# First differential pair projected in two token halves; the last pair's out-projection from step 2

## The diff under test

- Between the layers, `FirstPair` takes the place of `Modulation`. Tiles are finished in the order `SEQ`, so that the upper half of the tokens is complete with the fifth tile. The out-projection multiplies the upper half of its columns first; the h of the upper half of the tokens takes their weights' place once the last tile's first half product is done. q, k and v of that half are projected while the last tile goes through its chain, and k and q of the lower half behind it, in the same block; v of the lower half follows in `differential`. Packing and the distances of the bias table start in the block before as well.
- In `differential`'s last pair the early out-projection is given to steps 2 to 8 instead of 4 to 8; of tile 0 all rows' products of both halves go by weight row. The copies of the weights' high parts are made in steps 1 and 2, and the subtractions for the low parts are done by GpSimd instead of VectorE.
- The first two row tiles and the gate of each out-projection are loaded at the end of the attention block. In `stick_breaking`'s last pair the sums of the modulation (ada) are made four steps earlier.

```diff
+class FirstPair:
+    GROUPS = ((0, 1), (1, 1), (2, 1), (1, 0), (0, 0), (2, 0))
+    BANKS = (0, 1, 4, 3, 2, 5)
...
+    def hi(self, act, half, k):
+        m = self.m
+        self.turned_in(act, half, k)
+        self.nc.scalar.activation(m["h_hi"][:, k, self.cols(half)], m["y"][:, k, self.cols(half)], ACT.Identity,
+                                  bias=m["add_col"][1][:, k:k + 1],
+                                  scale=m["mul_col"][1][:, k:k + 1]).then_inc(self.hi_done, 1)
+
+    def lo(self, dve, half, k):
+        m, v = self.m, self.nc.vector
+        self.turned_in(dve, half, k)
+        h32 = m["h32"][k % 2][:, 0:HALF]
+        v.tensor_scalar(h32, m["y"][:, k, self.cols(half)], m["mul_col"][1][:, k:k + 1], m["add_col"][1][:, k:k + 1],
+                        ALU.mult, ALU.add).then_inc(self.full_done, 1)
+        dve.wait_ge(self.full_done, self.unit(half, k))
+        dve.wait_ge(self.hi_done, self.unit(half, k))
+        v.tensor_tensor(m["h_lo"][:, k, self.cols(half)], h32, m["h_hi"][:, k, self.cols(half)].bitcast(F32),
+                        ALU.subtract).then_inc(self.lo_done, 1)
+
+    def project(self, pe, half, kinds, ks):
+        m = self.m
+        for k in ks:
+            pe.wait_ge(self.hi_done, self.unit(half, k))
+            pe.wait_ge(self.lo_done, self.unit(half, k))
+            for kind in kinds:
...
+                for part, (w, h) in enumerate(((w_hi, "h_hi"), (w_hi, "h_lo"), (w_lo, "h_hi"))):
+                    mm = self.nc.tensor.matmul(bank[:, :], w[:, k, :], m[h][:, k, self.cols(half)],
+                                               start=(k == 0 and part == 0), stop=(k == KT - 1 and part == MULS - 1))
...
 class OutProjection:
+    SEQ = (0, 1, 2, 4, 3, 5, 6, 7)
...
+    def early_units(self):
+        rows = range(KT - 1)
+        for t in range(AHEAD):
+            high = [(t, h, k, part) for h in range(2) for k in rows for part in (0, 2)]
+            low = [(t, h, k, 1) for h in range(2) for k in rows] if t >= 2 else []
+            if self.layer == 0:
+                yield from sorted(high + low, key=lambda u: (u[1], u[3] == 1))
+            elif t == 0:
+                yield from sorted(high, key=lambda u: (u[2], u[1]))
+            else:
+                yield from high + low
...
 def stick_breaking
-    LAST_ADA_AT = {s: k for k, s in enumerate(range(7, 15))}
-    LAST_ADA_GROUP = 5
-    GATES_AT = 18
+    LAST_ADA_AT = {s: k for k, s in enumerate(range(3, 11))}
+    LAST_ADA_GROUP = 3
+    GATES_AT = 14
...
 def differential
-    OUT_HI_AT = {1: (0, 1), 2: (2, 3, 4, 5), 3: (6, 7)}
+    OUT_HI_AT = {1: (0, 1), 2: (2, 3, 4, 5, 6, 7)}
     OUT_LO_AT = {2 + k // 2: (k, k + 1) for k in range(0, KT, 2)}
-    EARLY_AT = {4: 0, 5: 1, 6: 2, 7: 3}
-    MULTIPLY = shares(outp.EARLY, [0] * 4 + [14, 28, 28, 42, 28])
+    EARLY_AT = {1: 0, 2: 1, 3: 2, 6: 3}
+    MULTIPLY = shares(outp.EARLY, [0] * 2 + [28, 28, 14, 14, 14, 28, 14])
...
-            proj.multiply(pe, 0, 0, 6 * GROUP, modulation)
+            first.project(pe, 0, (2,), range(KT))
+            first.packed(pe)
...
-                    for k in () if project else OUT_LO_AT.get(s, ()):      # VectorE
-                        outp.weights_lo(dve, k)
+                    for k in () if project else OUT_LO_AT.get(s, ()):      # GpSimd
+                        outp.weights_lo(pool, k)
...
 def project_out, TensorE
+            for j in range(FRESH):
+                for i in range(2):
+                    multiply(j, i)
+                    if j and first:
+                        turn(2 * (j - 1) + i)
+            if not first:
+                return
+            turn(6)
+            pe.wait_ge(scaled, 2 * (BEFORE + 6) + 2)
+            first.project(pe, 1, (0, 1), range(4))
+            pe.wait_ge(left_kept, 7)
+            pe.wait_ge(right_kept, 7)
+            first.project(pe, 1, (2,), range(4))
+            first.project(pe, 1, (0, 1, 2), range(4, 5))
+            turn(7)
+            first.project(pe, 1, (0, 1, 2), range(5, KT))
+            pe.wait_ge(scaled, 2 * (BEFORE + 7) + 2)
+            first.project(pe, 0, (1,), range(KT))
+            first.project(pe, 0, (0,), range(KT))
...
 def project_out, VectorE, end of its queue
+            finish(6)
+            keep_right(4)
+            renormalise(6)
+            for k in range(4):
+                first.lo(dve, 1, k)
+            keep_right(5)
+            keep_right(6)
+            finish(7)
+            first.lo(dve, 1, 4)
+            renormalise(7)
+            first.lo(dve, 1, 5)
+            keep_right(7)
+            for k in range(6, KT):
+                first.lo(dve, 1, k)
+            for k in range(KT):
+                first.lo(dve, 0, k)
+            for n in range(4):
+                first.pack_lo(dve, 1, n, n - 1)
+            for n in range(2, 4):
+                first.pack_lo(dve, 0, n, n + 1)
```

More of the change, by code:

```diff
@@ L178, in trunk @@
         sems[name] = [nc.alloc_semaphore(f"o_{name}{slot}") for slot in range(2)]
[L179 to L182, removed]
+    outp = [OutProjection(nc, m, sb, 0, (6, 7, 4, 5, 2, 3, 0, 1), sems)]
+    outp.append(OutProjection(nc, m, sb, 1, tuple(range(NT)), sems, outp[0]))
+    proj[1].unloaded = 16
+    first = FirstPair(nc, m, sb, proj[1], outp[0], sems, w_in[1])
+    stick_breaking(nc, m, pro, proj[0], outp[0], w_out[0], w_ada, x, gate_rows)
+    project_out(nc, m, sb, sems, 0, outp[0], x, x1, first)
+    differential(nc, m, pro, proj[1], outp[1], w_out[1], first, x1, gate_rows)
+    project_out(nc, m, sb, sems, 1, outp[1], x1, out, None)
 class Prologue:
@@ L672, in split_lo, with multiply @@
                              self.m["w_hi"][s][:, :, :].bitcast(F32), ALU.subtract).then_inc(self.lo_done, 1)
-    def multiply(self, pe, pair, first, last, modulation=None, freed=None):
+    def multiply(self, pe, pair, first, last, freed=None):
         m, nc = self.m, self.nc
@@ L811, in __init__ @@
+class OutProjection:
+    SEQ = (0, 1, 2, 4, 3, 5, 6, 7)
+    def __init__(self, nc, m, sb, layer, order, sems, before=None):
+        self.nc, self.m, self.layer, self.order, self.sems = nc, m, layer, order, sems
+        self.xt = [sb(f"o{layer}_x{s}", [P, D], F32, 128 + 4 * s) for s in range(2)]
+        self.gate = sb(f"o{layer}_gate", [P, D], F32, 144)
         self.parked = [sb(f"o{layer}_parked{t}", [P, D], F32, 96 + 4 * t) for t in range(AHEAD)]
@@ L815, in __init__ @@
         self.bank = m["pm"][6:8]
-        self.low_end = sb(f"o{layer}_low_end", [P, P], F32R, 144)
+        self.low_end = sb(f"o{layer}_low_end", [P, P], F32R, 148)
+        self.units = list(self.early_units())
+        assert len(self.units) == self.EARLY
+        self.units += self.late_units()
+        assert len(self.units) == self.ALL
+        groups = [(n >= self.EARLY, t, h) for n, (t, h, _, _) in enumerate(self.units)]
+        self.begins = {groups.index(g) for g in set(groups)}
+        self.ends = {len(groups) - 1 - groups[::-1].index(g) for g in set(groups)}
         if before:
@@ L840, in tokens, with load_rows, load_gate @@
         return slice(self.order[t] * P, self.order[t] * P + P)
+    def load_rows(self, sp, source):
+        for n in range(2):
+            sp.dma_start(self.xt[n][:, :], source[self.tokens(self.SEQ[n]), :]).then_inc(self.sems["x_loaded"][n], 16)
+    def load_gate(self, sp, gate_rows):
+        sp.dma_start(self.gate[:, :], gate_rows[self.layer:self.layer + 1, :].broadcast_to([P, D])
+                     ).then_inc(self.sems["gate_loaded"], 16)
     def load_weights(self, sp, w_out, freed=None):
@@ L869, with late_units @@
     SECOND = (2, 3, 0, 1)
[L871 to L885, removed]
+    def early_units(self):
[7 more added lines that the diff above has]
+                yield from sorted(high, key=lambda u: (u[2], u[1]))
+            else:
+                yield from high + low
+    def late_units(self):
+        for t in self.SECOND:
+            for h in range(2):
+                if t < 2:
+                    yield from ((t, h, k, 1) for k in range(KT - 1))
+                yield from ((t, h, KT - 1, part) for part in range(MULS))
     def early(self, t, h):
@@ L988, in multiply @@
             bank = self.late_bank(t)[h] if n >= self.EARLY else self.bank[h]
-            mm = self.nc.tensor.matmul(bank[:, :], y, w[:, k, h * HALF:(h + 1) * HALF], start=(i == 0),
-                                       stop=(i == size - 1))
-            if i == size - 1:
+            mm = self.nc.tensor.matmul(bank[:, :], y, w[:, k, h * HALF:(h + 1) * HALF], start=begins, stop=ends)
+            if ends:
                 mm.then_inc(signal, 1)
@@ L1007, in ended @@
     def ended(self, multiplies, late):
[L1009 to L1017, removed]
+        return [[self.units[n][:2] for n in range(f, l) if n in self.ends and (n >= self.EARLY) == late]
+                for f, l in multiplies]
 def halves(f, l):
@@ L1609, in _, with differential @@
             pair(PAIRS - 1, False)
[L1611 removed]
```

(227 more changed lines are left out.)

231 lines of the change are left out of this document (135 added, 96 removed).

## The computation

```python
cond = jax.nn.silu(c)
for i in range(DEPTH):                       # DEPTH = 2
    ada = cond @ w_ada[i] + b_ada[i]
    shift, scale, gate = jnp.split(ada[:, None, :], 3, axis=-1)
    h = rms_norm(x, g_pre[i]) * (1.0 + scale) + shift
    u = h @ w_in[i]                          # 1024 -> 4096: q, k, v and z
    mix_in, z = u[..., :3 * BRANCH_WIDTH], u[..., 3 * BRANCH_WIDTH:]
    y = stick_breaking_attention(mix_in) if i % 2 == 0 else diff_attention(mix_in, ...)
    y = (y * jax.nn.silu(z)) @ w_out[i]
    x = x + gate * rms_norm(y, g_post[i])
```

## The kernel as it stood

| | us |
|---|---|
| median of three runs | 1507.83 |
| the profiled execution's own time | 1509.28 |
| its span | 1507.5 |
| PE (TensorE) busy | 1386.4 (92%) |
| DVE (VectorE) busy | 1015.1 (67%) |
| ACT (ScalarE) busy | 905.6 (60%) |
| POOL (GpSimd) busy | 307.7 (20%) |
| one projection matmul, 128x512 (L701), mean | 0.407 |
| one weight split on GpSimd, 128x1024 (L671), mean | 2.387 |

### One profiled run, no edit

The page is one execution under the profiler, slowest core; times in us unless marked ns, Lnnn a source line. Parts: engine busy times, 40 slices in busy tenths (PEclk is TensorE's granted clock), DMA queues, the critical chain, the costliest instruction groups (busy, mean ns, idle before and its releaser), DMA issues. The chain is left out here.

```text
span 1507.5 us, 23392 instructions
## 1 busy us (share of the span) xinstructions
PE 1386.4 (92%) x7206; PEld 1139.0 (76%) x7206; DVE 1015.1 (67%) x1851; ACT 905.6 (60%) x1766; POOL 307.7 (20%) x248
## 2 busy tenths in 40 slices
PE   6889999999999999979896999999999999995888
PEld 3568888787878787867685778787787888784776
DVE  4557878787878797878568465656565665656435
ACT  3546656665656566774355375767675766766432
POOL 2013223232323232321000122222222213210000
PEclk8989999999999999999897999999999999997999
DMA  9111111121212120230052111000001000030014
GB/s 342 40 35 57 56 57 57 49 63 49 63 42 70 30 81 21 70 119 28 24 180 84 42 29 43 28 28 28 28 28 42 28 28 28 28 105 21 1 70 167
DMA packets 88590, 89.88 MB, mean 60 GB/s; under 512 B 3065, under 2 KB 68834, under 8 KB 88546
## 3 DMA queue, kind: packets, MB, share of 16 engines
q1 hardware_dynamic: 88256, 89.15, 18.7%
q10 hardware_dynamic: 290, 0.18, 0.1%
HBM read 80.92 MB, written 8.40 MB: 59 GB/s over the span
## 5 line engine op out<-in xcount | busy, mean ns | idle before, releaser
L701 PE MATMUL bank<-h_hi,w_hi 128*128 128x512 f32 x976 | 397.0, 407 | 10.3 <-DVE h_lo L610 5.1
L701 PE MATMUL bank<-h_hi,w_lo 128*128 128x512 f32 x976 | 393.0, 403 | 0.0
L701 PE MATMUL bank<-h_lo,w_hi 128*128 128x512 f32 x976 | 390.9, 401 | 0.0
L1597 POOL TENSOR_TENSOR sa<-sa,keep 128x128 f32<-128x128 f32 (+7 forms) x128 | 172.0, 1346 | 472.1 <-DVE keep L1459 472.1
L701 PEld LDWEIGHTS bank<-h_hi,w_hi 128*128 128x128 f32 x976 | 186.0, 191 | 42.2 <-issue 12.3
L701 PEld LDWEIGHTS bank<-h_hi,w_lo 128*128 128x128 f32 x976 | 185.5, 190 | 34.2
L701 PEld LDWEIGHTS bank<-h_lo,w_hi 128*128 128x128 f32 x976 | 185.6, 190 | 31.1
L1459 DVE TENSOR_TENSOR_SCAN keep<-keep 128x128 f32<-128x128 f32 (+7 forms) x128 | 175.4, 1371 | 16.2 <-ACT keep L1348 15.0
L671 POOL TENSOR_TENSOR w_lo<-w_raw,w_hi 128x1024 fp32r<-128x1024 f32 x31 | 74.0, 2387 | 338.8 <-ACT w_hi L665 338.8
L1347 ACT ACTIVATE sa<-bank 128x512 f32<-128x512 f32 (+2 forms) x192 | 94.3, 491 | 69.0 <-PE bank L1231 32.0
L1360 ACT ACTIVATE wt_hi<-bank 128x512 fp32r<-128x512 f32 (+2 forms) x192 | 87.5, 490 | 61.4 <-PE bank L1247 57.1
(11 more groups left out here) (229 smaller groups left out, 2899.1 us busy)
## 6 DMA issues: line engine op xcount, KB each, us to landing
w_raw<-in_w_in_dram SPq DMA_DIRECT2D x63, 512.0 KB, 4.1
ada_slice<-in_w_ada_dram SPq DMA_DIRECT2D x64, 256.0 KB, 2.7
p_ada<-in_w_ada_dram SPq DMA_DIRECT2D x8, 1024.0 KB, 13.2
wo_raw<-in_w_out_dram SPq DMA_DIRECT2D x8, 1024.0 KB, 4.9
p_x<-in_x_dram SPq DMA_DIRECT2D x8, 512.0 KB, 8.1
o_x<-in_x_dram SPq DMA_DIRECT2D x8, 512.0 KB, 4.1
x_between<-o_res SPq DMA_DIRECT2D x8, 512.0 KB, 2.8
o_x<-x_between SPq DMA_DIRECT2D x8, 512.0 KB, 4.1
```

The source lines that it names most:

```text
L701: mm = nc.tensor.matmul(self.bank[half][:, :], w[:, k, :], h[:, k, half * HALF:(half + 1) * HALF], start=(i == 0), stop=(i == GROUP - 1))
L1597: nc.gpsimd.tensor_tensor(a[:, at:S], a[:, at:S], m["keep"][KEEP[t]][:, at + 1:S + 1], ALU.mult).then_inc(weighted, 1)
```

## A guess before measuring

Between the layers a chain on the last tile, not TensorE, was taken as the bound; in the last differential pair, waits on VectorE with ScalarE full. 1507.8 - 9 - 8 = about 1491 us, range 1480 to 1503.

## Timing with the edit

New time over old: 0.9767, so faster.

The changed kernel takes 1471.54 us (median of four runs, 1471.35 to 1471.86); the kernel before took 1506.92 us beside it. The ratio is 0.9767, with a 95% interval of 0.975 to 0.9784: about 35 us faster.

A forecast was written before the change was run, and what follows sets the result against it.

The forecast's parts named there:

- I count 8 us of the roughly 17 us: Last differential pair: out-projection from step 2 fills TensorE's waits for biased scores (11.9 us) and early splits (5.7); 8 us gained.
- The low weights leave VectorE for GpSimd: Last differential pair: GpSimd takes the low weights from VectorE; counted within that pair's 8 us, with no size of its own.
- VectorE's queue some 75 us and about 13 us behind it: Between the layers: VectorE's one queue takes some 75 us, the last two projection groups and change of block about 13.
- The stage took about 100 us before ... 9 us gained: Between the layers: the stage, about 100 us before the change, was estimated to become 9 us shorter.
- The overlap that it put at up to 16 us: Between the layers: projecting half of the tokens inside the last tile's chain could hide about 16 us.
- The slower rival: Steps 2 and 3: out-projection matmuls delay scores, later steps lack filler, VectorE's queue holds back bank releases; 1514 us, chance 0.08.
- The tail after the last product stays: After the last out-projection product, at the kernel's end: the tail stays as it was, with no gain counted.

## Review

### Why the prediction was right in direction and short by half

The main cause of the measured outcome: of 37.4 us between the two traces, 21.0 come from the last differential pair (its stretch from the first score to the first matmul of the last block), where the out-projection's matmuls now stand in TensorE's queue from step 2 on and fill it while ScalarE copies the weights and VectorE biases the scores. With these matmuls alone given to steps 4 to 8 again (and the splits of two tiles that wait for them), the pair took 110.8 us instead of 92.6, TensorE's idle time in it rose from 11.8 to 25.8 us (26.2 in the kernel before), and the kernel took 1486.5 us instead of 1471.5. The 21.0 hold some scatter of the clock: the same new pair took 94.2 us in two other traces and the old pair 111.0 us inside the changed kernel, so 17 to 21 us is what the runs show. The second cause, 14.3 us, is what was done between the layers, above all the projection of half of the tokens inside the last tile's chain: with that half moved behind the chain, and nothing else, the stage took 99.5 us instead of 89.3 and the kernel 1481.1. By the ratios to the kernel before, putting back the old last pair costs about 15 us and moving the half projection about 8, of the 35 us gained; the rest was not isolated.

- **"I count 8 us of the roughly 17 us" in the last pair: this step failed.** The term measured 17 to 21 us. It was mis-sized twice. First, the prediction took TensorE's waits for VectorE's biased scores (11.9 us) and for the early splits (5.7 us) and counted half, because ScalarE's eight high copies stay. In the changed kernel both waits are gone whole, and against them TensorE waited 4.6 us for ScalarE: 2.0 for a copy and 2.6 for a parked result. Idle time fell by 14.4 us, from 26.2 to 11.8, although ScalarE was nearly as full as before (9.74 of 10 us in one slice), because other work stood in TensorE's queue. That the copies cost only one wait fits the order of the first tile's out-projection products, which go by weight row and so follow the copies as they come; this order was not tried alone. Second, the prediction read the clock of 0.51 and 0.64 in the slices and put no time on it: 6.6 us of the 21.0 are the same matmuls in shorter records, at a mean clock of 0.98 instead of 0.89. In the other traces of the old and the new pair this part was as small as 2.6 us (84.9 us busy with the old pair, 82.4 with the new).
- **The low weights leave VectorE for GpSimd: right as a help, wrong as a gain of its own.** With the new schedule it is worth about 4 us of the kernel (ratio 0.9795 without it, 0.9767 with it, intervals that just overlap) and 6 to 8 us of the pair, 4.3 of them idle time. With the last pair's old schedule it costs: 118.2 us for the pair with GpSimd, 111.0 with VectorE, and 4.7 us of the kernel (1494.0 against 1489.3). The likely reason is in the last section.
- **"VectorE's queue some 75 us and about 13 us behind it": right in number; as a path, right only at its end.** The queue up to the last h_lo ended at 822.2 us, 74 us after the stage began at 748.3, and TensorE took 15.4 us behind it: 89.3 us against the 88 of the sum. But TensorE itself was busy 85.5 of these 89.3 us and waited for h_lo 0.8 us in all. Its own work now fills the stage as much as VectorE's queue does, and the prediction had no term for that; that the two came out so close is in part luck.
- **"The stage took about 100 us before ... 9 us gained": the step failed on its other side.** By its own terms the prediction had 100 - 88 = 12 us and wrote 9, with no row for the rest; and the stage before took 103.6 us, not 100. The gain was 14.3 us: 10.7 of idle time and 3.6 of a clock that stayed at 1.00. The overlap that it put at up to 16 us, also without a row, is worth 10.1: that much of the stage went back in the run with the half projection behind the chain, 8.65 of idle time (12.45 instead of 3.80) and 1.48 of the clock. The remaining 4.2 us were not isolated.
- **The last stick-breaking pair was left out of the sum.** It gave 4.5 us in the traces. With the modulation's sums put back to their old steps, in one run, it lost 1.5 us of that. The other 3 us go with a clock that fell to the lower level in the trace of before after a wait of 2.64 us (0.50 in the next 8 us) and hardly fell in that run after the same wait (0.87). So about 3 of the 37 us can't be put down to the change with certainty.
- **The slower rival: its first step came about, its cost did not.** It held that out-projection matmuls queued ahead of the scores would wait for ScalarE's copies and delay the scores, that later steps would lack filler, and gave 1514 us without working it out. They did wait for a copy, 2.0 us, and the biased scores of steps 3 and 4 did come 3.7 to 6.7 us later after the pair's start than before. But the matmuls that delayed them were due in any case; by step 6 the scores were ahead, the last one started 59.5 us after the pair's start instead of 72.1, and the pair is 17 to 21 us shorter.
- **"The tail after the last product stays": right.** The last block took 52.77 us in both, so loading its first rows and the gate earlier gained nothing there.

### What to carry to other kernels

Where an engine's queue is in order and the next steps wait for another engine, look for work that is already due later and whose inputs come piece by piece: put it ahead of the wait, in the order in which the pieces come. Here a ScalarE that was 97% busy beside it cost 4.6 us of waits, against 17.6 us of waits that went, and scores that came some us later did not lengthen the pair. Price a gap of TensorE with its clock: 15 to 31% of these gains was the same matmuls at a higher granted clock, and that share differs from trace to trace. Moving work to an idle engine can change its sign with the schedule around it, as GpSimd's did here; try it with the schedule, not alone.

### What the runs showed of the hardware

Some of VectorE's instructions stand still beside GpSimd. In the changed kernel's last pair three of VectorE's instructions with two SBUF inputs took 2.04, 3.28 and 3.03 us; the same forms take 0.48, 1.08 and 1.28 us where GpSimd is idle (run with the low weights on VectorE). Timeline of VectorE, changed kernel:

```profile
1341.51 2.04 DVE L2106 SCALAR_TENSOR_TENSOR a<-a,stat,b 128x256 f32<-128x256 f32 x1
...
1354.24 3.28 DVE L1041 TENSOR_TENSOR o_ahead_lo<-y,o_ahead_hi 128x896 fp32r<-128x896 f32 x1
...
1357.78 3.03 DVE L2130 SCALAR_TENSOR_TENSOR y<-y,lam,z_sig 128x1024 f32<-128x1024 f32 x1
```

the same three with the low weights on VectorE, where GpSimd is idle:

```profile
1337.80 0.48 DVE L2106 SCALAR_TENSOR_TENSOR a<-a,stat,b 128x256 f32<-128x256 f32 x1
...
1351.98 1.08 DVE L1041 TENSOR_TENSOR o_ahead_lo<-y,o_ahead_hi 128x896 fp32r<-128x896 f32 x1
...
1355.06 1.28 DVE L2130 SCALAR_TENSOR_TENSOR y<-y,lam,z_sig 128x1024 f32<-128x1024 f32 x1 [1.66 <-ACT z_sig L1981]
```

and GpSimd in the changed kernel:

```profile
1338.55 4.71 POOL L986 TENSOR_TENSOR wo_lo<-wo_raw,wo_hi 128x1024 fp32r<-128x1024 f32 x2 [10.56 <-ACT wo_hi L981]
1343.52 16.20 POOL L986 TENSOR_TENSOR wo_lo<-wo_raw,wo_hi 128x1024 fp32r<-128x1024 f32 x6 [0.26 <-ACT wo_hi L981]
```

The first ends at 1343.55, just after GpSimd's pair (1343.26); the six GpSimd subtractions behind it are longer too, 2.70 us each (16.20 / 6) against a mean of 2.39 for the same form in the kernel before. Instructions that read a PSUM bank (the biased scores, 0.69 us for 128x512) do not slow, and two others with two SBUF inputs in this stretch took no longer either (1.08 and 0.61 us). The Trainium skill, "SBUF — State Buffer", section "SBUF: two separate sides", says that a VectorE instruction with two SBUF inputs and a GpSimd instruction that reads SBUF share a port pair as an exclusive lock for the whole instruction. The trace agrees for the three: each lost 1.6 to 2.2 us, less than one GpSimd subtraction. Together they lose 5.5 us, against about 9.4 us of VectorE's work saved (eight of 1.17 us). With the last pair's old schedule two such stalls (1.77 us instead of 0.62, and 3.37 instead of 1.28) lie right in front of the biased scores for which TensorE waits: the longest such wait was 10.2 us with GpSimd and 7.8 without. The changed kernel has one more such stall, ahead of the first differential pair: a minimum over the bias table took 3.32 us (1.23 before) beside a GpSimd split, and TensorE's first score then waited 2.0 us for VectorE; taking it away was not tried.

The granted clock is not settled by the wait alone: after one wait of 2.64 us at the same place of the last stick-breaking pair it was at the lower level in the kernel before (0.50 in the next 8 us) and mostly at the upper one in the run with the modulation's sums put back (0.87), and with it went about 3 us of that stretch. The kernel before differs in this from one execution to the next: of its 14 executions run beside the experiments the two fastest took 1504.4 and 1504.9 us at a mean granted clock of 0.970 and 0.971, the two slowest 1510.2 and 1510.3 us at 0.967.
